# Moving 19 of 32 modulation column sums into the projection stage, and reordering weight splits, in a two-block transformer kernel

### Which function is being tuned?

```python
def second_block(x, c, w_ada, b_ada, norm1_g, w_in, ...):
    mod = jax.nn.silu(c) @ w_ada[l] + b_ada[l]            # 6 x 1024
    sh1, sc1, gt1, sh2, sc2, gt2 = jnp.split(mod, 6, axis=-1)
    h = modulate(rmsnorm(x, norm1_g[l]), sh1, sc1)        # h * (1 + sc) + sh
    proj = h @ w_in[l]
    ...
    x = x + gt1[:, None, :] * (y @ w_out[l])
    h2 = modulate(rmsnorm(x, norm2_g[l]), sh2, sc2)
    x = x + gt2[:, None, :] * peer_ffn(h2, w_peer_q[l], peer_sub_keys[l], peer_u[l], peer_v[l])
    return rmsnorm(x, final_g)
```

### What does the change do?

Of the 32 columns summed at the junction 13 stay; the other 19 are summed in groups of 3 and 4 between the projection's blocks, into a bank that the projection leaves free, and VectorE adds their bias after the seventh unit of the recurrence. The band's bias, the keys and the gate bias get other places in memory and semaphores of their own, and are loaded at other times. Besides, the program order of splits changes in five places: the first two blocks are split in halves; the convolution's tiles, its output stage and the output mix split a block at another point; the query stage splits two blocks ahead of its first use and has two more banks; the last early expert blocks are split after the first expert's weights are made.

```diff
+BAND_AFTER = 32
+AT_MIX = 13
...
-        place[0] = arena + 3 * 8192
         bias = sb("bias", [P, AH, 3 * P])
+        place[0] = ada_w_at
         sk = sb("sk", [P, 2 * PH, NK])
-        gbias = sb("gbias", [P, 2 * BH])
...
# GpSimd
+            pool.dma_start(gbias[:], gate_bias).then_inc(gate_bias_in, 16)
...
+                if n == BAND_AFTER:
+                    pool.wait_ge(mixed, HEADS)
+                    pool.wait_ge(ukv_read, 4)
+                    pool.wait_ge(rotated, 2)
+                    pool.dma_start(bias[:], band_bias).then_inc(band_in, 16)
...
-            pool.wait_ge(mod_summed, 6)
-            pool.dma_start(bias[:], band_bias).then_inc(band_in, 16)
-            pool.dma_start(sk[:], sub_keys).then_inc(band_in, 16)
-            pool.dma_start(gbias[:], gate_bias).then_inc(band_in, 16)
+            pool.wait_ge(ada_added, 6 * DC)
+            pool.dma_start(sk[:], sub_keys).then_inc(keys_in, 16)
...
# TensorE
-            first_features(block_no(0))
-            features(block_no(1), 1, xh, xl)
+            first_features(0)
+            first_features(1)
...
-            def mod_sums(part):
-
-                pe.wait_ge(ada_added, (part + 1) * DC)
-                to = wk[:, MOD_BANK] if part < 2 else acc[:, 3]
-                for j in range(part * DC, (part + 1) * DC):
-                    mm = pe.matmul(to[:, j:j + 1], ada_acc[:, part, (j % DC) * P:(j % DC + 1) * P],
+            def mod_columns(first, last, to):
+
+                for j in range(first, last):
+                    pe.wait_ge(ada_added, (j // DC + 1) * DC)
+                    mm = pe.matmul(to[:, j:j + 1], ada_acc[:, j // DC, (j % DC) * P:(j % DC + 1) * P],
                                    const("ones")[:, 0:1], start=True, stop=True)
...
             norm_sums("mix")
-            for part in range(2, 6):
-                mod_sums(part)
+            mod_columns(2 * DC, 2 * DC + AT_MIX, acc[:, 3]).then_inc(mod_summed, 1)
+            mod_done = [2 * DC + AT_MIX]
+
+            def more_mod(count):
+
+                mm = mod_columns(mod_done[0], mod_done[0] + count, wk[:, 3])
+                mod_done[0] += count
+                if mod_done[0] == 6 * DC:
+                    mm.then_inc(mod_summed, 1)
...
                     if k == 9:
+                        more_mod(4)
                         pe.wait_ge(conv_kept, 8)
                     elif s == 0:
+                        more_mod(3)
                         pe.wait_ge(proj_act, 1)
...
                     if 17 <= k < 20:
+                        if k == 17:
+                            more_mod(3)
                         pe.wait_ge(proj_act, 2)
...
                 mm.then_inc(w_turned, 1)
+                if unit in (1, 3, 5):
+                    more_mod(3)
                 if unit + 1 < TB * BH:
                     m_scores(unit + 1)
...
-                wait(pe, qp_ready, k - 2)
-                features(blk, blk[0] % RING, gxh, gxl, n=T + 2)
+                if k >= 5:
+                    pe.wait_ge(qp_ready, k - 2)
+                if k in (3, 4):
+                    features(blk, k - 1, gxh, gxl, n=T + 2, to=acc)
+                else:
+                    features(blk, blk[0] % RING, gxh, gxl, n=T + 2)
...
# ScalarE
             def conv_tile(c, blk):
-                ahead(blk)
                 ahead(after(blk, 1))
                 ahead(after(blk, 2))
+                ahead(after(blk, 3))
                 keep_conv(c)
...
-            for i in range(NK - RING, NK):
-                early(i, i % RING, i // RING, block_no(p0 + i), keep=True)
...
-            weights_hi(0, 0, None)
+            for i in range(NK - RING, NK):
+                early(i, i % RING, i // RING, block_no(p0 + i), keep=True)
+                if i == NK - 2:
+                    weights_hi(0, 0, None)
...
# VectorE, a convolution tile
-                if not first:
-                    ahead(blk)
                 used(blk)
                 v.tensor_tensor(gc[:], rs2, wk[:, 0, 0:T], ALU.mult).then_inc(gate_copied, 1)
+                if not first:
+                    ahead(after(blk, 1))
...
-                ahead(after(blk, 2) if first else after(blk, 1))
+                if first:
+                    ahead(after(blk, 2))
...
                 v.tensor_tensor(cv[:, 1], cv[:, 2], rs[:], ALU.mult).then_inc(conv_scaled, 1)
+                ahead(after(blk, 3))
...
-            dve.wait_ge(mod_summed, 6)
-            biased(2 * DC, 6 * DC, acc[:, 3])
-            scaled_gain(1, "norm2")
+            dve.wait_ge(mod_summed, 2)
+            biased(2 * DC, 2 * DC + AT_MIX, acc[:, 3])
             v.engine_nop().then_inc(mod_ready, 1)
+
+            def last_mod():
+
+                dve.wait_ge(mod_summed, 3)
+                biased(2 * DC + AT_MIX, 6 * DC, wk[:, 3])
+                scaled_gain(1, "norm2")
+                v.engine_nop().then_inc(mod_ready, 1)
...
             q0 = block_no(FIRST["peer_q"])
             ahead(q0)
+            ahead(after(q0, 1))
+            ahead(after(q0, 2))
...
-                    dve.wait_ge(act_ready, NK)
+                    dve.wait_ge(act_ready, KEPT[j] + 1)
...
-            for j in range(2):
-                weigh(j, j, 0)
-                rest(j, j)
+            weigh(0, 0, 0)
+            rest(0, 0)
+            ahead(block_no(p0 + NK - 1))
+            weigh(1, 1, 0)
+            rest(1, 1)
```

More of the change, by code:

```diff
@@ L187, in build @@
         root = sb("root", [P, 2 * TB])
+        gbias = sb("gbias", [P, 2 * BH])
         gs = sb("gs", [P, DC])
@@ L214, in build @@
         ada_acc = sb("ada_acc", [P, 6, D])
+        ada_w_at = place[0]
         ada_w = sb("ada_w", [P, 2, D])
@@ L315, in build @@
         band_in = sem("band_in")
+        keys_in = sem("keys_in")
+        gate_bias_in = sem("gate_bias_in")
         set_up = sem("set_up")
@@ L422, in build, with query_bank @@
         rs2 = rt[:, 0, 0:T]
+        def query_bank(k):
+            return acc[:, k - 1] if k in (3, 4) else wk[:, (FIRST["peer_q"] + k) % RING]
         def norm_bank(name):
@@ L567, in norm_sums, with first_features @@
                     norm_sum(name, c)
-            def first_features(blk):
+            def first_features(n):
+                blk = block_no(n)
                 for c in range(DC):
                     if c == 0:
-                        pe.wait_ge(half_lo, 1)
+                        pe.wait_ge(half_lo, n + 1)
                     elif c == DC // 2:
@@ L577, in first_features @@
                     pe.wait_ge(normed, normed_before("conv") + c + 1)
-                    mm = three(wk[:, 0, 0:T], piece(wh, blk, c * P, c * P + P), piece(wl, blk, c * P, c * P + P),
+                    mm = three(wk[:, n, 0:T], piece(wh, blk, c * P, c * P + P), piece(wl, blk, c * P, c * P + P),
                                xh[:, c], xl[:, c], c == 0, c == DC - 1)
@@ L614, in _ @@
             add_out("conv_out", yh, yl, conved_lo, DC, "ffn1")
-            def mod_sums(part):
-                pe.wait_ge(ada_added, (part + 1) * DC)
-                to = wk[:, MOD_BANK] if part < 2 else acc[:, 3]
-                for j in range(part * DC, (part + 1) * DC):
-                    mm = pe.matmul(to[:, j:j + 1], ada_acc[:, part, (j % DC) * P:(j % DC + 1) * P],
+            def mod_columns(first, last, to):
+                for j in range(first, last):
+                    pe.wait_ge(ada_added, (j // DC + 1) * DC)
+                    mm = pe.matmul(to[:, j:j + 1], ada_acc[:, j // DC, (j % DC) * P:(j % DC + 1) * P],
                                    const("ones")[:, 0:1], start=True, stop=True)
-                mm.then_inc(mod_summed, 1)
+                return mm
             def ffn(stage, norm, turn, beside=None):
@@ L836, in first_mod_sums @@
             def first_mod_sums():
-                for part in range(2):
-                    mod_sums(part)
+                mod_columns(0, 2 * DC, wk[:, MOD_BANK]).then_inc(mod_summed, 1)
             ffn("ffn2", "ffn2", 1, first_mod_sums)
             norm_sums("mix")
-            for part in range(2, 6):
-                mod_sums(part)
+            mod_columns(2 * DC, 2 * DC + AT_MIX, acc[:, 3]).then_inc(mod_summed, 1)
[5 more added lines that the diff above has]
+                    mm.then_inc(mod_summed, 1)
             def proj(k):
@@ L919, in _ @@
                 mm.then_inc(m_mixed, 1)
+            pe.wait_ge(mod_ready, 3)
             norm_sums("final")
@@ L976, in key_scores @@
                 pe.wait_ge(qp_ready, 4 * g + 4)
-                pe.wait_ge(band_in, 48)
+                pe.wait_ge(keys_in, 16)
                 for b in range(TB):
@@ L1163, in _ @@
                 nc.scalar.activation(xh[:, c], h[:, c], ACT.Copy, scale=gain("conv", c)).then_inc(normed_hi, 1)
[L1164 to L1168, removed]
+                if c % 4 == 3:
+                    n = c // 4
+                    sc_e.wait_ge(raw_in[n], 16)
+                    nc.scalar.activation(wh[:, n, 0:512], raw[:, n, 0:512], ACT.Copy).then_inc(half_hi, 1)
```

(53 more changed lines are left out.)

### What does the profiler show before the change?

How to read it: one execution, slowest core, us unless ns; L and a number is a source line. 1 busy time by engine, 2 the same in 40 slices (tenths; PEclk the granted TensorE clock), 3 DMA queues, 4 the chain that set the end, 5 groups by cost and what they waited for, 6 DMA issues and landing times.

```text
span 1666.5 us, 38335 instructions
## 1 busy us (share of the span) xinstructions
PE 1638.4 (98%) x13558; PEld 1604.9 (96%) x13558; DVE 1320.7 (79%) x2175; ACT 868.0 (52%) x1388; POOL 94.6 (6%) x180
## 2 busy tenths in 40 slices
PE   8999999999999999999999999999999999999998
PEld 7999999888999998989999999999999999999998
DVE  6778777886777767677769999989997777777776
ACT  5454445645444466665565454555555544444443
POOL 0000000000000000000000000000000211111110
PEclk9999999999999989999999999999999999999998
DMA  6567787444777745444456678765555777777773
GB/s 223 183 198 258 254 255 253 149 152 145 234 252 255 247 166 164 141 138 146 149 171 214 223 240 232 232 190 162 169 167 175 228 232 233 231 231 232 233 230 127
DMA packets 107899, 338.05 MB, mean 203 GB/s; under 512 B 13344, under 2 KB 29728, under 8 KB 107584
## 3 DMA queue, kind: packets, MB, share of 16 engines
q1 hardware_dynamic: 76032, 275.81, 51.7%
q0 software_dynamic: 13232, 44.19, 8.8%
q10 hardware_dynamic: 18576, 17.28, 3.0%
HBM read 319.79 MB, written 17.43 MB: 202 GB/s over the span
## 4 chain that ended last, share of the span: by engine, by line
PE 82%; DVE 13%; ACT 2%; issue 2%; DMA 0%; ACTq 0%; SPq 0%; DVEq 0%
PE wk L509 14%; PE wk L510 13%; PE wk L511 13%; PE acc L509 11%; PE acc L511 11%; PE acc L510 11%; DVE wl L1616 5%; PE acc L1030 3%; PE wk L561 1%; ACT wh L1097 1%; PE wk L732 1%; PE acc L621 1%; DVE idx L2289 1%; DVE idx L2283 1%; DVE s L2285 0%
## 5 line engine op out<-in xcount | busy, mean ns | idle before, releaser
L1097 ACT ACTIVATE wh<-raw 128x1024 fp32r<-128x1024 f32 x521 | 550.9, 1059 | 504.7 <-PE acc L511 254.0
L1616 DVE TENSOR_TENSOR wl<-raw,wh 128x1024 fp32r<-128x1024 f32 x521 | 637.5, 1224 | 183.4 <-ACT wh L1097 178.9
L509 PE MATMUL wk<-xh,wh 128*128 128x256 f32 x2232 | 632.0, 283 | 7.5 <-DVE wl L1616 2.5
L510 PE MATMUL wk<-xl,wh 128*128 128x256 f32 x2232 | 621.5, 278 | 0.0
L511 PE MATMUL wk<-xh,wl 128*128 128x256 f32 x2232 | 621.4, 278 | 0.0
L509 PEld LDWEIGHTS wk<-xh,wh 128*128 128x128 f32 x2232 | 421.9, 189 | 12.4 <-DVE wl L1616 5.8
L510 PEld LDWEIGHTS wk<-xl,wh 128*128 128x128 f32 x2232 | 422.5, 189 | 0.2
L511 PEld LDWEIGHTS wk<-xh,wl 128*128 128x128 f32 x2232 | 422.0, 189 | 0.0
L509 PE MATMUL acc<-ph,wh 128*128 128x256 f32 x1024 | 287.8, 281 | 2.2 <-DVE pl L2418 2.2
L510 PE MATMUL acc<-pl,wh 128*128 128x256 f32 x1024 | 287.7, 281 | 0.0
L511 PE MATMUL acc<-ph,wl 128*128 128x256 f32 x1024 | 287.7, 281 | 0.0
(11 more groups left out here) (350 smaller groups left out, 2189.8 us busy)
## 6 DMA issues: line engine op xcount, KB each, us to landing
raw<-stream SPq DMA_DIRECT2D x522, 512.0 KB, 4.2
ada_w<-ada POOLq DMA_DIRECT2D x48, 512.0 KB, 5.0
put_off<-acts ACTq DMA_DIRECT2D x125, 128.0 KB, 3.2
acts<-put_off POOLq DMA_DIRECT2D x125, 128.0 KB, 3.0
bias<-band_bias POOLq DMA_DIRECT2D x1, 1536.0 KB, 8.9
h<-x_in SPq DMA_DIRECT2D x2, 512.0 KB, 6.3
sk<-sub_keys POOLq DMA_DIRECT2D x1, 1024.0 KB, 9.7
out<-sq SPq DMA_DIRECT2D x4, 256.0 KB, 2.1
```

Of the source, the lines that this page charges most:

```text
L509: pe.matmul(out_ap, a_hi, b_hi, start=start, stop=False, skip_group_check=skip)
L510: pe.matmul(out_ap, a_hi, b_lo, start=False, stop=False, skip_group_check=skip)
L1097: nc.scalar.activation(wh[:, blk[0] % RING], raw[:, blk[0] % RING], ACT.Copy).then_inc(hi_ready, 1)
L1616: v.tensor_tensor(wl[:, s], raw[:, s], wh[:, s].bitcast(F32), ALU.subtract).then_inc(lo_ready, 1)
```

### How fast was the old version?

| | |
|---|---|
| time, median of 3 runs | 1660.72 us (1659.11 to 1668.85) |
| the profiled execution's own time, its span | 1668.26 us, 1666.5 us |
| busy: TensorE matmul, weight load | 1638.4 us (98%), 1604.9 us (96%) |
| busy: VectorE, ScalarE, GpSimd | 1320.7 us (79%), 868.0 us (52%), 94.6 us (6%) |
| chain that ended last | PE 82%, DVE 13%, ACT 2%, issue 2% |
| granted TensorE clock, mean | 0.991 |
| HBM | 202 GB/s over the span |

### What was predicted before the run?

The prediction took TensorE to bound the kernel almost everywhere (busy 98% of the span). Its terms, about 6 + 4.5 + 1, made some 11.5 us off 1660.7: 1649 us, range 1642 to 1657.

### What happened to the run time?

The kernel now needs 0.65% less time.

The changed kernel takes 1650.1 us (median of 20 runs, 1636.41 to 1662.27) against 1659.91 us before (20 runs, 1649.57 to 1678.63): ratio 0.9935, 95% interval 0.9913 to 0.9957. The ratio leaves out executions in a slower state and so is not quite the quotient of the two medians (0.9941). The profiled execution of the changed kernel took 1637.62 us (span 1635.9 us), that of the kernel before 1668.26 us. These 30 us are three times the difference of the medians, so the two traces show more than the change.

What follows compares the result with a forecast made beforehand.

Steps and rivals of the forecast that it cites:

- TensorE bounds the kernel: Whole kernel: TensorE busy 98% of the span, chain of waits on it 82%; only its idle or lower-clock time can be won.
- The junction gives about 9 us at full clock: Ahead of the projection, largest piece: 13 sums kept end the first two blocks near 603, not 611.8; about 5 if clock falls.
- The 19 sums cost 4.9 us in the projection: Projection stage: 38 moved matmuls cost about 4.9 us, waits on decay tiles and two small copies hide perhaps 3.
- The order of the splits removes 4 to 5 us: Low-part split waits (5.3 us, six places) and experts' first weights (2.2 us): about 4 to 5 of 7.5 us removed.
- The loads move to times when nothing waits for them: Loads of bias, keys and gate bias: moved to times when nothing waits for them; no size of their own given.
- The sum, 11.5 us off: Whole kernel: about 6 + 4.5 + 1, so some 11.5 us off 1660.7.
- the last term of the sum: The 1 in about 6 + 4.5 + 1: 1 us off, stated without a source.
- The other way: Convolution loop: one more split wait (1.22 us) in each of seven tiles, junction's gain eaten: near 1669 us; no separate chance.

### Why was the prediction right?

The kernel became 0.65% faster (ratio 0.9935, interval 0.9913 to 0.9957; 1650.1 us where 1649 was forecast). The main cause is the new order of the weight splits, 7.4 us in the traces, with the smaller junction close behind: 6.7 us, or 5.2 after the costs that came with it. Which of the two is larger lies within the spread of the traces, where the junction's gain is 4.5 to 7.9 us. The prediction had both, but took the junction for the largest piece.

The splits: with the old number of sums at the junction and all else of the change kept, the convolution, the output mix, the queries and the early expert blocks keep their shorter times, and the execution time keeps a ratio of 0.9954 (0.992 to 0.9989), about 7.6 us. With the old order of splits and the smaller junction alone these stages are as long as before. The junction: with 13 sums instead of 32, TensorE reaches the first projection matmul 4.40 us after the last norm sum, in both traces of the changed kernel, instead of 9.1 to 11.7 us in three traces of the kernel before. With all 32 sums put back, and nothing else undone, it takes 9.34 us again, and the stretch through the first two projection blocks 17.67 us instead of 11.53. In execution times the junction's part alone is not clear of noise: ratio 0.9985 (0.9949 to 1.002).

Point by point:

- *TensorE bounds the kernel, and only its idle time and its time at the lower clock can be won.* Right for what the change wins. But the kernel has a third kind of loss, which the prediction did not see: the distance between matmuls while TensorE is busy at a granted clock of 1.00. The same matmul follows the one before it after 113 ns in some executions and after 118 in others, so stages are compared below between executions with the same spacing.
- *The junction gives about 9 us at full clock, about 5 if the clock still falls.* From the last norm sum to the third projection block, the mean over the traces goes from 18.3 us (19.42, 16.19, 19.29) to 11.6 (11.53, 11.69), a gain of 6.7, between the two. The clock did fall, though for less time than before: in the changed kernel it was 0.53 for 3.5 us, after the 26 matmuls of one column and a wait of TensorE of 1.23 us for its first input. The first two blocks therefore end near 600.1 us, 1.9 us after the last part of their input (597.76 + 0.49), not 0.7. The other part of the spread is the kernel before itself, whose clock at the junction was low for longer in one trace than in another.
- *The 19 sums cost 4.9 us in the projection, of which idle time hides 3.* Cheaper: the stretch to the branch blocks grows from 158.9 us (mean of three) to 159.0 (mean of two), and to 159.4 at the most. The forecast took its price of 0.129 us a matmul (3.6 us for 28) from a stretch with a mean granted clock of 0.84; in the projection, at 1.00, the matmuls of a group start 0.095 to 0.1 us apart, which makes 3.7 us for all 38. They were put in front of waits, and 3.7 us of waits went with them: 1.6 on the decay tiles and 2.1 on three small copies by ScalarE.
- *The order of the splits removes 4 to 5 us.* More: between equal spacings the convolution gains 3.3 us (76.7, mean of three, to 73.37), the output mix 0.8 (45.58 to 44.80), the queries 1.4 (56.87 to 55.48), and the stretch up to the first expert output 1.9 (418.8 to 416.9, means). That is 7.4. The waits on the low-part split shrank from 5.3 us to 1.8, and the wait of 2.2 us for the experts' first weights vanished; two waits that the sum had left out, on the convolution's first gate and on the query stage's input, shrank from 1.3 us to 0.5 each.
- *The loads move to times when nothing waits for them.* Wrong for the band's bias. Its 1.5 MB share the DMA engines with the weight stream in the second FFN; a block of the stream then came so late that ScalarE stood idle for 5.4 and 6.1 us in the two traces of the changed kernel, until 0.6 us after the load had landed, and TensorE waited for the low part of the hidden tile, 1.1 and 1.8 us. The late block is in all four traces with the load there and in none of the four without it. Its price is less certain. With the load moved back to the junction TensorE's wait is gone, but that execution ran its second FFN at the wider spacing of 118 ns; and with the 32 sums put back and the load left in the FFN, also at 118 ns, the block was 4.3 us late without a wait of TensorE. So the wait costs 0 to 1.8 us. In the trace with 1.8 us the spacing also went from 113 to 118 ns at the end of that wait and stayed there to the end of the FFN; whether the wait brought that on is not shown. The Trainium skill, in DMA: Bandwidth & Descriptors, section Queues, rings and completion order, says that each DMA engine goes round among the queues that have work for it; the late block, 4.3 to 6.1 us while the load was under way, agrees.
- *The sum, 11.5 us off.* From the traces it is 6.7 + 7.4 - 0.1 - 1.4 (mean of 1.1 and 1.8) = 12.6; the medians give 9.8, and the ratio's interval 7.1 to 14.4 (of 1659.91). That the forecast lies so near is in part luck: the splits gave 2.9 us more than the 4.5 in the sum, while the last term of the sum, 1 us for which it names no source, has no counterpart in the traces, and the late block, which it did not see, cost up to 1.8.
- *The other way, near 1669 us by one more wait in each convolution tile:* did not happen; the convolution got shorter.

What the prediction could not know is how little one pair of profiles says here. The profiles of before and after differ by 30.6 us of span. Of that, 13.4 us are the expert output stage (361.77 to 348.33), whose loop the change leaves as it was: in a third trace of the kernel before, that stage took 349.69 us.

### What carries over to other kernels?

Work that fills a wait is free only up to the length of the wait: compare where the filler ends with where the awaited input ends, and move the surplus in front of other waits, in small pieces (here 3.7 us of sums in front of 3.7 us of waits). Take the price of such work from a stretch with the granted clock at which it will run. A load that is off every chain is not free when it shares DMA engines with a stream that runs two blocks ahead; place it where the stream stands still. And before a stage of a profile is put down to a change, compare the count of matmuls in equal stretches of two profiles of the same program.

### What did the runs show that was not expected?

TensorE has two spacings for the same matmul of 128x128 by 256 columns, 113 and 118 ns, with the granted clock at 1.00 and no idle in either. A stage's loop mostly keeps one of them to its end. In the second FFN the kernel before had 709 matmuls in 80 us in one execution and 681 in the next. But it can change inside a loop: in the second trace of the changed kernel the second FFN went from the narrow to the wide spacing after a wait of TensorE of 1.8 us, here in 25 us before and 25 us behind it (length and busy us, count, granted clock, DMA):

```profile
416.00:441.00 25.00, 25.00 (x223) 1.00 0.81 282
445.00:470.00 25.00, 25.00 (x215) 1.00 0.79 263
```

Of the three weight loads of a product only the second (L510) takes longer in the profile, by 4 ns; the three matmuls together are some 13 ns further apart (an estimate from the expert output stage: 361.77 and 348.33 us over 3071 steps), so the longer load alone does not account for the difference. The rows give the count, then busy us and mean ns of one. The kernel before with the wider spacing, in the expert output stage,

```profile
L510 PEld LDWEIGHTS acc<-pl,wh 128*128 128x128 f32 x736 | 141.3, 192 | 0.0
L511 PEld LDWEIGHTS acc<-ph,wl 128*128 128x128 f32 x737 | 138.3, 188 | 0.0
```

and the same program with the narrower one:

```profile
L510 PEld LDWEIGHTS acc<-pl,wh 128*128 128x128 f32 x765 | 143.6, 188 | 0.0
L511 PEld LDWEIGHTS acc<-ph,wl 128*128 128x128 f32 x765 | 143.6, 188 | 0.0
```

VectorE's and ScalarE's splits take the same time in either (1226 and 1060 ns in the kernel before at 118, 1225 and 1063 in the changed one at 113). What decides it was not tried, and stays open; the second and the third trace of the kernel before came from two chips, but a change inside one loop shows that the chip alone does not decide it. Its price is large beside the change: 12 us in the expert output stage alone (361.77 to 349.69), and it is likely, though not shown, that most of the 26 us over which single executions of the changed kernel spread come from it.

The Trainium skill, in TensorE: Matmul & The Clock Gate, section Back-to-back issue gap, gives for an isolated gap at full clock the columns over 2.4 GHz plus 2.5 ns; an estimate from that page is 109 ns for 256 columns. The same section says that in a stream of weight loads and matmuls, as here, both set the spacing, so the isolated gap need not be met; the runs have 113 and 118, and the measurement decides.
